# The last three work items of a mixture of experts kept on chip, summed in PSUM by row groups

## Chip, cores and metric

One Trainium2 chip, one core. The metric is the device time of one launch in microseconds, the median over runs of the same program.

## What is computed

One layer of a decoder trunk over 264 tokens: 256 prompt rows and 8 sample rows, each of 1024 channels. A token mixer (pooling and retention branches) is followed by a routed channel mixer, a residual and a final norm. The change touches the channel mixer's end:

```python
logits = xf @ w_router + b_router                  # 32 experts
top_val, top_idx = lax.top_k(logits, 4)            # 4 of 32 per token
comb = softmax(top_val) spread to 32 columns
for e in range(32):                                # every expert: 1024 -> 2 x 1024 -> 1024
    hh = xf @ w_expert_in[e] + b_expert_in[e]
    gate, lin = min(hh[:, :1024], 7), clip(hh[:, 1024:], -7, 7)
    act = (lin + 1) * gate * sigmoid(1.702 * gate)
    y = y + comb[:, e] * (act @ w_expert_out[e] + b_expert_out[e])
x = x + gate2(c) * y                               # gate2: one row for the prompt, one per sample
out = rmsnorm(x, final_norm_g)
```

All of it is float32; weights are read once, 12.6 MB per expert.

## The kernel before

The program is written engine by engine; each engine runs its own instructions in order and waits on semaphores. After the token mixer `xT` holds x transposed (channels on partitions), the router's results are turned into a list of **items**: an item is one expert with up to 32 of its tokens (`SLOTS`). There are at least 32 items and at most 65; their number is read from `cum_i` into a register, and with these inputs it is 49. Item numbers q run from 0 to 48. The experts' weights come in order on SyncE's queue, six chunks of 2 MB an expert (`expert(e, j)`: 0 to 3 the first layer, 4 and 5 the second) into six buffers; chunk j of the next expert is issued when `chunk_used[j]` says that the last item of this one has used it.

For item q TensorE runs, in this order: `biases(q)`, `hidden(0)`, `turn_hidden(q-1)`, `hidden(1)`, `outward(q-1)`, `gather(q+1)`, `hidden(2)`, `hidden(3)`, `turn_gathered(q+1)`, `pick(q+1)`. `gather` picks the item's 32 token rows by products with a one-hot matrix (`picked`) in four column groups, `pick` reads the slots' token numbers and weights. ScalarE's `squash` and VectorE's part (`make_act` after the change; written in the loop before) make the activation. `outward` writes the item's output as four pieces of 32 rows x 256 columns, one in each quadrant of PSUM bank 2. ScalarE's `take_outward` scales them by the token weights into `ostage`, 32 x 1024, by four operations. GpSimd's `scatter` adds these rows to `moe_rows` in HBM with an indirect accumulating DMA.

Behind the last item: `rows_turned_back` (TensorE) and `take_rows` (ScalarE) bring `xT` back to rows (`x1_rows`), the gates are spread over the tokens by products (L991, L993), SyncE waits for the last scatter and reloads all 264 rows of `moe_rows` (L496, `y_in`), VectorE multiplies by the gate and adds x (`add_rows`, L1557 and L1558), ScalarE squares with an accumulator (L1192), VectorE applies the final norm (L1568), SyncE stores three tiles (L500): prompt rows 0 to 127, 128 to 255 and the 8 samples.

Lines that the steps name: L922 `hidden`, L946 `outward`'s products, L937 its biases, L891 `gather`, L899 `pick`, L511 every transpose on TensorE, L915 `biases`, L1164 `take_outward`, L1688 the scatter, L1526 VectorE's `take_gathered`, L1673 the load of `g_final`, L999 ScalarE's first loads, L754 a plain projection by 128 x 128 weights.

Of the kernel before, what the change touches and what calls it, by code (L numbers as in the profile page):

```python
# [15 lines left out]
BF16 = mybir.dt.bfloat16  # L16
U32 = mybir.dt.uint32
I32 = mybir.dt.int32
# [43 lines left out]
SLOT_STEPS = 2  # L62
CHUNKS = 6
# [51 lines left out]
def trunk_kernel(nc, x_prompt, x_sample, c_prompt, c_sample, state_pool, state_ret, w_ada, b_ada, norm1_g, w_in,  # L115
# [7 lines left out]
    with ctx:  # L123
# [116 lines left out]
        x1_rows = new("x1_rows", [P, 3, D])  # L240
        gate_rows = new("gate_rows", [NB, D])
# [34 lines left out]
        y_out = [at(f"y_out{t}", [P, D], rows_at + 4096 * t) for t in range(3)]  # L276
        y_in = [at(f"y_in{t}", [P, D], ring_at + 4096 * t) for t in range(3)]
# [15 lines left out]
        def each(ap, n):  # L293

            return ap.unsqueeze(2).broadcast_to([ap.shape[0], ap.shape[1], n])

# [39 lines left out]
        x1_turned, x1_copied = sem("x1_turned"), sem("x1_copied")  # L336
# [20 lines left out]
        rows_in, gates_spread = [sem(f"rows_in{t}") for t in range(3)], sem("gates_spread")  # L357
        y_added, y_squared, y_ready, y_stored = sem("y_added"), sem("y_squared"), sem("y_ready"), sem("y_stored")
# [35 lines left out]
        def _(sp):  # L394
# [94 lines left out]
            items = sp.value_load(cum_i[0:1, E - 1:E], min_val=E, max_val=ITEMS)  # L489
            for j in range(2):  # L490
                sp.wait_ge(chunk_used[j], items)
                sp.sem_inc(paced, 1)
            sp.wait_ge(rows_free, items + 1)
            sp.sem_inc(paced, 1)
            for t, (t0, n) in enumerate(TILES):
                sp.dma_start(y_in[t][0:n], moe_rows[t0:t0 + n]).then_inc(rows_in[t], 16)  # L496
# [12 lines left out]
        def _(pe):  # L509
# [300 lines left out]
            pe.wait_ge(rows_back, 16 * 7)  # L810
# [45 lines left out]
            for t in range(3):  # L856
                mm = nc.tensor.matmul(ps[0:E, 1, COUNTS:COUNTS + 1], mask_h[:, t, :], ones_h[:, 0:1], start=(t == 0), stop=(t == 2))
            mm.then_inc(counted, 1)

            def ends_counted():  # L860
                pe.wait_ge(items_summed, 1)
                for last, table in ((False, "upper"), (True, "ident")):
                    nc.tensor.matmul(ps[:, 1, ENDS:ENDS + E], item_nb[:], const(table, E)[:, 0:E], start=not last, stop=last)
                for last, table in ((False, "upper"), (True, "ident")):
                    mm = nc.tensor.matmul(ps[0:E, 1, END:END + 1], const(table, E)[:, 0:E], item_nb[:, 0:1], start=not last, stop=last)
                mm.then_inc(counted, 1)

            def items_due():
                pe.wait_ge(dues_ready, 1)
                nc.tensor.matmul(ps[:, 5, P:P + ITEMS + 1], ones[0:E], item_due[:], start=True, stop=True)  # L870
                nc.tensor.matmul(ps[:, 5, 2 * P:2 * P + ITEMS + 1], item_nb[:], item_due[:], start=True, stop=True).then_inc(dues_summed, 1)

            def rows_turned_back(first, end):
                for g in range(first, end):
                    t, half = g // 2, g % 2
                    t0, n = TILES[t]
                    if g >= 3:
                        pe.wait_ge(x1_copied, g - 2)
                    for k in range(4):
                        mm = turn(ps[0:n, (1, 6, 7)[g % 3], k * P:(k + 1) * P], xT[:, 4 * half + k, t0:t0 + n])  # L880
                    mm.then_inc(x1_turned, 1)

            def gather(q, first=False):
                pe.wait_ge(picked_ready, 3 * q + 3)
                for t, (t0, n) in enumerate(TILES):
# [4 lines left out]
                    for g in range(SIDES):  # L890
                        mm = nc.tensor.matmul(side(6, g)[:, 0:QUARTER], picked[0:n, t, 0:SLOTS], rows[0:n, t, g * QUARTER:(g + 1) * QUARTER],  # L891
# [3 lines left out]
            def pick(q, e):  # L895
                pe.wait_ge(picked_ready, 3 * q + 3)
                for t in range(3):
                    values = slot_v[:, t, 0, :] if e is None else slot_v[:, t, bass.ds(e, 1), :].rearrange("p a b -> p (a b)")
                    mm = nc.tensor.matmul(ps[:, 5, 0:2], picked[:, t, :], values, start=(t == 0), stop=(t == 2))  # L899
# [832 lines left out]
```

## Time and profile before

| | us |
|---|---|
| median of 3 runs (1532.78 to 1533.7) | 1533.31 |
| the profiled execution's own time | 1529.73 |
| its span, first to last instruction | 1528.0 |
| TensorE busy in the span | 1259.7 (82%) |
| VectorE / ScalarE / GpSimd busy | 356.3 / 307.9 / 183.5 |

The profile is of one execution; its rows give times from the span's start. 534 MB moved in the span. The chain of work that ended last is made of TensorE for 56% of the span and of DMA for 40%.

### The profile page before, as it was taken

Reading aid. Unit: us, or ns where it says so; the run is one execution under the profiler, and the core shown is the slowest. Engines: PE = TensorE matmul, PEld = TensorE weight load, DVE = VectorE, ACT = ScalarE, POOL = GpSimd, SP = SyncE. Lnnn points to the kernel's source line nnn. Section 1 sums busy time; section 2 is a strip of 40 time slices with the busy share of each in tenths; the row PEclk is TensorE's granted clock in tenths of the full one; section 3 lists DMA queues with packets and bytes.
Section 4 is the critical chain, followed back from the end, with each engine's and each line's share of the span. In section 5 each row is a group of like instructions: output and inputs, shape, how many; then the busy total and the mean of one; then the engine's idle time right before and its main releaser. Section 6 shows DMA issues by size and latency. Waiting matters only on the chain.

```text
span 1528.0 us, 27699 instructions
## 1 busy us (share of the span) xinstructions
PE 1259.7 (82%) x10935; PEld 692.7 (45%) x10936; DVE 356.3 (23%) x756; ACT 307.9 (20%) x638; POOL 183.5 (12%) x300
## 2 busy tenths in 40 slices
PE   6999999999999789999954698496969666954694
PEld 3777887767887434444421243132423222421241
DVE  1023113333631322222211122121222112211123
ACT  3100122442100222222211122121212111211123
POOL 0240100100180001111000011000100000100010
PEclk9999999999999899999987699797989888987697
DMA  9876734999555388799999999999999999999994
GB/s 367 303 286 227 267 111 149 386 371 402 184 179 226 139 342 338 285 419 421 415 427 427 425 412 423 425 419 426 415 418 411 429 423 416 417 429 426 422 411 170
DMA packets 76681, 534.38 MB, mean 350 GB/s; under 512 B 6428, under 2 KB 7540, under 8 KB 49793
## 3 DMA queue, kind: packets, MB, share of 16 engines
q1 hardware_dynamic: 67330, 503.47, 80.5%
q0 software_dynamic: 8928, 29.54, 6.0%
q10 hardware_dynamic: 391, 0.93, 0.2%
q8 instruction: 22, 0.36, 0.1%
q14 instruction: 10, 0.08, 0.0%
HBM read 508.38 MB, written 28.09 MB: 351 GB/s over the span
## 4 chain that ended last, share of the span: by engine, by line
PE 56%; DMA 40%; DVE 2%; SPq 1%; issue 1%; ACT 0%; DVEq 0%; ACTq 0%; POOL 0%; POOLq 0%
DMA ring<-in_w_expert_in_dram 21%; PE ps L754 16%; PE ps L922 12%; DMA moe_ring<-in_w_expert_out_dram 11%; PE ps L946 9%; DMA moe_ring<-in_w_expert_in_dram 5%; PE ps L511 2%; PE ps L891 2%; PE ps L796 2%; PE ps L837 2%; PE ps L803 2%; PE ps L783 2%; DMA ring<-in_w_in_dram 1%; DMA ring<-in_w_ada_dram 1%; PE ps L558 1%; PE ps L637 1%
## 5 line engine op out<-in xcount | busy, mean ns | idle before, releaser
L922 PE MATMUL ps<-ring,xgT 128*32 128x512 f32 x2352 | 318.7, 664 | 179.0 <-DMA ring<-in_w_expert_in_dram 178.5
L754 PE MATMUL ps<-hT,ring 128*128 128x264 f32 x1152 | 268.8, 391 | 6.1 <-DMA ring<-in_w_in_dram 4.7
L754 PEld LDWEIGHTS ps<-hT,ring 128*128 128x128 f32 x1152 | 218.5, 192 | 59.4 <-issue 14.6
L922 PEld LDWEIGHTS ps<-ring,xgT 128*32 128x32 f32 x2352 | 66.2, 116 | 318.3 <-DMA ring<-in_w_expert_in_dram 185.5
L946 PE MATMUL ps<-moe_ring,actT 128*32 128x256 f32 x3136 | 181.7, 380 | 4.7 <-DMA moe_ring<-in_w_expert_out_dram 4.2
L1526 DVE TENSOR_TENSOR xg<-ps,sh_q 128x256 f32<-128x256 f32 x49 | 20.8, 425 | 554.9 <-PE ps L891 554.9
L1164 ACT ACTIVATE ostage<-ps,slots_w 32x256 f32<-32x256 f32 x196 | 91.6, 467 | 285.9 <-PE ps L946 284.1
L946 PEld LDWEIGHTS ps<-moe_ring,actT 128*32 128x32 f32 x3136 | 99.3, 110 | 86.1 <-issue 18.0
L922 PE MATMUL ps<-moe_ring,xgT 128*32 128x512 f32 x784 | 93.7, 595 | 21.3 <-DMA moe_ring<-in_w_expert_in_dram 21.3
L891 PE MATMUL ps<-rows,picked 128*32 128x256 f32 (+1 forms) x1200 | 81.8, 386 | 1.3 <-DVE picked L1481 1.3
L1156 ACT COPY actT<-ps 128x256 f32<-128x256 f32 x49 | 18.3, 373 | 306.7 <-PE ps L511 306.7
L1678 POOL CAST bias_sel<-ct 96x32 bf16 x49 | 10.2, 208 | 545.9 <-PE ps L922 290.5
L1536 DVE TENSOR_SCALAR glu_g<-ps 64x512 f32<-64x512 f32 x49 | 33.5, 683 | 178.8 <-PE ps L922 178.8
L1688 POOL DMA_INDIRECT moe_rows<-ostage,slot_u x49 | 65.7, 1342 | 35.4 <-issue 34.5
L1147 ACT COPY lin<-ps 64x512 f32<-64x512 f32 x49 | 28.5, 582 | 179.2 <-PE ps L922 179.2
L922 PEld LDWEIGHTS ps<-moe_ring,xgT 128*32 128x32 f32 x784 | 22.9, 109 | 87.2 <-DMA moe_ring<-in_w_expert_in_dram 45.0
L891 PEld LDWEIGHTS ps<-rows,picked 128*32 128x32 f32 (+1 forms) x1200 | 33.4, 108 | 39.6 <-issue 20.6
L511 PEld LDWEIGHTS ps<-ct,act 64*128 64x128 f32 x196 | 27.2, 211 | 52.9 <-issue 52.9
L1517 DVE TENSOR_SCALAR picked<-ct,item_base,rankm 128x128 f32<-128x128 f32 x147 | 42.2, 343 | 25.4 <-issue 25.4
L1683 POOL COPY slot_u<-slots_u 128x1 uint32 x49 | 9.1, 185 | 299.0 <-ACT ostage L1164 299.0
L1267 DVE COPY projT<-ps 128x264 f32<-128x264 f32 x20 | 8.7, 433 | 129.6 <-PE ps L754 129.5
L899 PEld LDWEIGHTS ps<-slot_v,picked 128*128 128x128 f32 x300 | 37.9, 193 | 2.0 <-issue 1.2
(285 smaller groups left out, 1135.3 us busy)
## 6 DMA issues: line engine op xcount, KB each, us to landing
ring<-in_w_expert_in_dram SPq DMA_DIRECT2D x96, 2048.0 KB, 12.3
moe_ring<-in_w_expert_out_dram SPq DMA_DIRECT2D x64, 2048.0 KB, 12.0
moe_ring<-in_w_expert_in_dram SPq DMA_DIRECT2D x32, 2048.0 KB
ring<-in_w_in_dram SPq DMA_DIRECT2D x18, 2048.0 KB, 12.1
ring<-in_w_ada_dram SPq DMA_DIRECT2D x12, 2048.0 KB, 8.7
ring<-in_state_ret_dram SPq DMA_DIRECT2D x8, 1024.0 KB, 10.8
vslot<-in_state_ret_dram SPq DMA_DIRECT2D x8, 1024.0 KB, 10.8
out_dram<-ring POOLq DMA_DIRECT2D x8, 1024.0 KB, 9.1
```

What stands on the lines that cost most here:

```text
L511: return nc.tensor.transpose(out, in_, ident[0:in_.shape[0], 0:in_.shape[0]])
L754: mm = nc.tensor.matmul(ps[:, j, 0:T], ring[s][:, k, j * P:(j + 1) * P], hT[:, k, :], start=(k == 0), stop=(k == KC - 1))
L783: mm = nc.tensor.matmul(ps[:, bank, 0:T], a[:, k, m * P:(m + 1) * P], projT[:, Q0 + k, :], start=(k == 0), stop=(k == KC - 1))
L796: mm = nc.tensor.matmul(ps[:, bank, 0:T], b0[:, k, m * P:(m + 1) * P], projT[:, V0 + k, :], start=(k == 0), stop=False)
L891: mm = nc.tensor.matmul(side(6, g)[:, 0:QUARTER], picked[0:n, t, 0:SLOTS], rows[0:n, t, g * QUARTER:(g + 1) * QUARTER], start=(t == 0), st ...
L899: mm = nc.tensor.matmul(ps[:, 5, 0:2], picked[:, t, :], values, start=(t == 0), stop=(t == 2))
L922: mm = nc.tensor.matmul(side(0, g), xgT[:, a, j * SLOTS:(j + 1) * SLOTS], w[:, a, g * COL:(g + 1) * COL], start=False, stop=(j == 3 and a ...
L946: mm = nc.tensor.matmul(side(2, g)[:, 0:QUARTER], actT[:, a, h * SLOTS:(h + 1) * SLOTS], w[:, a, g * QUARTER:(g + 1) * QUARTER], start=Fal ...
L1164: mv = nc.scalar.activation(ostage[:, g * QUARTER:(g + 1) * QUARTER], ps[side, 2, 0:QUARTER], ACT.Copy, scale=slots_w[side, bass.ds(q, 1)])
L1517: ts(picked[:, t, :], const("slot"), item_base[:, bass.ds(q, 1)], rankm[:, t, bass.ds(e, 1)], ALU.add, ALU.is_equal).then_inc(picked_ready, 1)
L1536: ts(glu_g[:], ps[0:2 * SLOTS, 0, :], LIMIT, None, ALU.min).then_inc(glu_ready, 1)
L1688: pool.indirect_dma_start(out=moe_rows, out_offset=bass.IndirectOffsetOnAxis(ap=slot_u[0:SLOTS, 0:1], axis=0), in_=ostage[:], in_offset=No ...
```

## The change

1. The last three items (`prev - 1`, `prev`, `prev + 1`, with `prev` = number of items - 2) are no longer scattered to HBM. ScalarE's `take_scaled` evicts such an item's output in one operation as it stands, 128 partitions (four groups of 32 slots) x 256 columns, into `out_rows`. VectorE multiplies it by the gates (`gate_outward`) and makes one-hot matrices of the slots' token numbers (`spread_slots`). TensorE's `combine` adds the 32 slots to their tokens: for each of two token tiles and each row group g of 32 partitions, a product of 32 x 128 by 32 x 256 into PSUM bank 4 + g, and one product for the sample rows.
2. Banks 4 to 7 hold the sum for the 256 prompt rows from item 24 (`BEGIN_AT`) on: `sums_begun` zeroes them and adds x from `xT` by 16 products with the identity. `gather`, `pick` and `turn_hidden` move to banks 1 and 3, the counts to bank 6.
3. The rows that the other items scattered are reloaded by ScalarE's queue: the 256 prompt rows behind its squash of item `prev`, the sample rows (four loads of 8 rows x 256 columns) behind its eviction of that item. VectorE multiplies by the gate row spread over 128 partitions, and `rows_added` adds them to the sum by eight products with the identity. SyncE has no reload any more.
4. The gates are loaded by GpSimd behind `routes_ready`: `gate_all` (one row to 128 partitions), four pieces `gate_side`, four pieces `gate_sample`.
5. At the end the squares and the final multiply read the sum in PSUM; `x1_rows`, `rows_turned_back`, `take_rows` and `add_rows` are gone. The sample rows have their own sum in SBUF (`sample_sum`), added to x in banks 0 and 1 behind the last item.

```diff
 @block.tensor
+            def sums_begun():
+                for g in range(SIDES):
+                    nc.tensor.matmul(ps[:, ACC + g, :], zero_h[:, 0:P], zero_h[:], start=True, stop=False)
+                    for t in range(2):
+                        for k in range(2):
+                            nc.tensor.matmul(ps[:, ACC + g, t * QUARTER + k * P:t * QUARTER + (k + 1) * P], xT[:, 2 * g + k, t * P:(t + 1) * P], ident, start=False, stop=False)
+            def rows_added():
+                pe.wait_ge(sum_fed, FED_ROWS)
+                for t in range(2):
+                    for g in range(SIDES):
+                        nc.tensor.matmul(ps[:, ACC + g, t * QUARTER:(t + 1) * QUARTER], ident, y_in[t][:, g * QUARTER:(g + 1) * QUARTER], start=False, stop=False)
+            def combine(i):
+                pe.wait_ge(sum_fed, FED_OUT[i])
+                for t in range(2):
+                    for g in range(SIDES):
+                        slots = slice(SLOTS * g, SLOTS * (g + 1))
+                        mm = nc.tensor.matmul(ps[:, ACC + g, t * QUARTER:(t + 1) * QUARTER], slot_rows[slots, t * P:(t + 1) * P], gated[slots], start=False, stop=(i == 2 and t == 1))
+                mm.then_inc(combined, 1)
+                nc.tensor.matmul(ps[0:SIDES * TS, 2, QUARTER:2 * QUARTER], slot_samples[:], out_rows[:], start=True, stop=True).then_inc(combined, 1)
...
-            with pe.Fori(1, items) as q:
+            def item(q, kept=False):
...
                 hidden(3, e)
+                if kept:
+                    combine(0)
                 turn_gathered(q + 1)
...
-            rows_turned_back(0, 3)
-            turn_hidden(items - 1)
-            outward(items - 1, last, True)
...
+            with pe.Fori(1, BEGIN_AT) as q:
+                item(q)
+            sums_begun()
+            with pe.Fori(BEGIN_AT, prev) as q:
+                item(q)
+            item(prev, True)
...
+            biases(prev + 1)
+            pe.wait_ge(xgT_ready, prev + 2)
+            hidden(0, last)
+            turn_hidden(prev)
+            hidden(1, last)
+            pe.wait_ge(sum_fed, FED_SAMPLES[0])
+            outward(prev, before)
+            hidden(2, last)
+            hidden(3, last)
+            rows_added()
+            combine(1)
+            turn_hidden(prev + 1)
+            pe.wait_ge(sum_fed, FED_SAMPLES[1])
+            outward(prev + 1, last)
...
+                nc.tensor.matmul(ps[0:TS, h, :], zero_h[:, 0:TS], zero_h[:], start=True, stop=False)
+            for k in range(KC):
+                nc.tensor.matmul(ps[0:TS, k // 4, (k % 4) * P:(k % 4 + 1) * P], xT[:, k, TP:T], ident, start=False, stop=False)
+            combine(2)
+            pe.wait_ge(sum_fed, FED_ALL)
+            for g in range(SIDES):
+                mm = nc.tensor.matmul(ps[0:TS, g // 2, (g % 2) * QUARTER:(g % 2 + 1) * QUARTER], ident[0:SIDES * TS, TS * g:TS * (g + 1)], sample_sum[:], start=False, stop=(g % 2 == 1))
 @block.scalar
+            take_hidden(prev - 1)
+            take_scaled(prev - 1)
+            squash(prev)
+            act_e.wait_ge(rows_free, prev)
+            act_e.wait_ge(xg_ready, prev + 2)
+            act_e.sem_inc(paced, 1)
+            for t in range(2):
+                act_e.dma_start(y_in[t][:], moe_rows[t * P:(t + 1) * P]).then_inc(rows_in, 16)
+            take_hidden(prev)
+            take_scaled(prev)
+            for g in range(SIDES):
+                act_e.dma_start(sample_rows[TS * g:TS * (g + 1)], moe_rows[TP:T, g * QUARTER:(g + 1) * QUARTER]).then_inc(rows_in, 16)
+            squash(prev + 1, True)
+            take_hidden(prev + 1)
+            take_scaled(prev + 1)
 @block.vector
+            spread_slots(prev - 1)
+            take_gathered(prev + 1)
+            dve.wait_ge(gates_in, 16 * 2 * SIDES)
+            gate_outward(prev - 1)
+            make_act(prev)
+            take_slots(prev + 1, bass.ds(prev + 1, 1))
+            add_samples(0)
+            dve.sem_inc(sum_fed, 1)
+            spread_slots(prev)
+            dve.wait_ge(late_in, 32)
+            dve.wait_ge(rows_in, 16 * (2 + SIDES))
+            for t in range(2):
+                tt(y_in[t][:], y_in[t][:], gate_all[:], ALU.mult).then_inc(sum_fed, 1)
+            gate_outward(prev)
+            make_act(prev + 1)
+            step(tt(sample_sum[:], sample_sum[:], sample_rows[:], ALU.add))
+            add_samples(1)
+            dve.sem_inc(sum_fed, 1)
+            spread_slots(prev + 1)
+            gate_outward(prev + 1)
...
+            add_samples(2)
+            tt(sample_sum[:], sample_sum[:], gate_sample[:], ALU.mult).then_inc(sum_fed, 1)
             variance(0)
             variance(1)
             finish_rows(0)
+            finish_rows(1)
             variance(2)
             finish_rows(2)
 @block.gpsimd
             pool.dma_start(g_final[:], final_norm_g.unsqueeze(0).broadcast_to([P, D])).then_inc(late_in, 16)
+            pool.dma_start(gate_all[:], kept_rows[1, 0:1].broadcast_to([P, D])).then_inc(late_in, 16)
+            for g in range(SIDES):
+                cols = slice(g * QUARTER, (g + 1) * QUARTER)
+                pool.dma_start(gate_side[SLOTS * g:SLOTS * (g + 1)], kept_rows[1, 0:1, cols].broadcast_to([SLOTS, QUARTER])).then_inc(gates_in, 16)
+                pool.dma_start(gate_sample[TS * g:TS * (g + 1)], kept_rows[1, 1:NB, cols]).then_inc(gates_in, 16)
```

ScalarE's order at the end stays: squares of tile 0 and 1, root 0, square of tile 2, roots 1 and 2.

## Rows read from the trace of the kernel before

**Rows 1.** The page, 40 equal slices of the span, DMA busy tenths.

```profile
DMA  9876734999555388799999999999999999999994
```

**Rows 2.** Stretches of the span: busy time of each engine, PEclk, DMA share, GB/s.

```profile
540.00:560.00 20.00, 16.42 (x202) 6.15 (x190) 4.30 (x11) 5.11 (x9) 2.05 (x4) 1.00 1.00 425
560.00:600.00 40.00, 39.20 (x484) 17.91 (x484) 11.22 (x29) 10.37 (x22) 3.99 (x9) 1.00 0.70 276
...
633.00:660.00 27.00, 25.77 (x320) 11.65 (x324) 7.76 (x20) 7.55 (x16) 2.09 (x5) 1.00 1.00 418
```

**Rows 3.** Timeline: start, us, engine, line, tiles, count, [idle before, releaser].

```profile
535.60 0.56 POOL L1673 DMA_DIRECT2D g_final<-in_final_norm_g_dram  x1 [13.05 <-DVEq L1511]
...
558.47 1.92 PE L922 MATMUL ps<-moe_ring,xgT 128*32 128x512 f32 x16 [1.31 <-DMA moe_ring<-in_w_expert_in_dram]
...
787.49 1.92 PE L922 MATMUL ps<-ring,xgT 128*32 128x512 f32 x16 [0.88 <-DMA ring<-in_w_expert_in_dram]
...
817.38 1.92 PE L922 MATMUL ps<-ring,xgT 128*32 128x512 f32 x16 [0.63 <-DMA ring<-in_w_expert_in_dram]
...
963.16 3.56 PE L922 MATMUL ps<-ring,xgT 128*32 128x512 f32 x16 [11.36 <-DMA ring<-in_w_expert_in_dram]
```

**Rows 4.** The chain that ended last, its end: start, us, what.

```profile
1487.28 14.10 DMA moe_ring<-in_w_expert_out_dram
1501.43 1.98 PE ps L946 x32
...
1507.17 3.41 DMA moe_rows<-ostage,slot_u
...
1510.72 3.28 DMA y_in<-moe_rows
...
1514.13 1.23 DVE y_out L1557
...
1524.44 1.27 DVE y_out L1568
```

**Rows 5.** Timeline of ScalarE and VectorE in the last 40 us.

```profile
1488.72 0.42 DVE L1526 TENSOR_TENSOR xg<-ps,sh_q 128x256 f32<-128x256 f32 x1 [6.58 <-PE ps L891]
...
1503.90 1.91 ACT L1164 ACTIVATE ostage<-ps,slots_w 32x256 f32<-32x256 f32 x4 [2.77 <-PE ps L946]
...
1521.46 1.06 ACT L1192 ACTIVATE y_sq<-y_out 8x1024 f32<-8x1024 f32 x1 [1.19 <-DVE y_out L1558]
1521.60 1.28 DVE L1568 SCALAR_TENSOR_TENSOR y_out<-y_out,small,g_final 128x1024 f32<-128x1024 f32 x1
```

**Rows 6.** Timeline of TensorE: products of 264 columns behind gaps, loads of weights.

```profile
331.94 5.34 PE L754 MATMUL ps<-hT,ring 128*128 128x264 f32 x16 [2.48 <-DMA ring<-in_w_in_dram]
...
353.53 3.83 PE L754 MATMUL ps<-hT,ring 128*128 128x264 f32 x16 [2.24 <-DMA ring<-in_w_in_dram]
...
1493.20 0.76 PEld L899 LDWEIGHTS ps<-slot_v,picked 128*128 128x128 f32 x6
```

**Rows 7.** Timeline of TensorE, items 47 and 48.

```profile
1483.59 3.64 PE L946 MATMUL ps<-moe_ring,actT 128*32 128x256 f32 x64
...
1491.12 1.92 PE L922 MATMUL ps<-moe_ring,xgT 128*32 128x512 f32 x16 [0.61 <-DMA moe_ring<-in_w_expert_in_dram]
...
1495.83 0.67 PE L511 MATMUL ps<-ct,act 64*128 64x64 f32 x4 [0.42 <-DVE act L1545]
...
1497.05 1.93 PE L946 MATMUL ps<-moe_ring,actT 128*32 128x256 f32 x32 [0.33 <-ACT actT L1156]
```

**Rows 8.** Issues of DMA, KB each, median us to landing; an issue of ScalarE's queue.

```profile
y_in<-moe_rows SPq DMA_DIRECT2D x2, 512.0 KB, 3.8
...
moe_rows<-ostage,slot_u POOLq DMA_INDIRECT x49, 7.5
...
sh_q<-kept_rows POOLq DMA_DIRECT2D x4, 32.0 KB, 5.8
...
1.69 0.89 ACTq L999 DMA_DIRECT2D rows<-in_norm_g_dram  x2
```

More of the change, by code:

```diff
@@ L869, in items_due @@
                 pe.wait_ge(dues_ready, 1)
[L870 to L881, printed above, removed]
+                nc.tensor.matmul(ps[:, 1, DUES:DUES + ITEMS + 1], ones[0:E], item_due[:], start=True, stop=True)
@@ L1149, in squash @@
                 act_e.sem_inc(hidden_taken, 1)
-                take_gathered(q + 1)
+                if not last:
+                    take_gathered(q + 1)
                 act_e.wait_ge(glu_ready, q + 1)
@@ L1545, in _ @@
                 tt(act[:], glu_l[:], glu_s[:], ALU.mult).then_inc(act_ready, 1)
-                take_slots(q + 1, bass.ds(q + 1, 1))
-            for j in range(2, CHUNKS):
-                dve.wait_ge(chunk_used[j], items)
-            step(nc.vector.memset(small[:, 2:5], 0.0))
-            dve.wait_ge(gates_spread, 1)
-            def add_rows(t):
-                n = TILES[t][1]
-                bank = 0 if t < 2 else 6
-                gates = ps[0:n, bank:bank + 2, :].rearrange("p b n -> p (b n)")
-                dve.wait_ge(rows_in[t], 16)
-                step(tt(y_out[t][0:n], y_in[t][0:n], gates, ALU.mult))
-                tt(y_out[t][0:n], y_out[t][0:n], x1_rows[0:n, t, :], ALU.add).then_inc(y_added, 1)
+            take_slots(0, slice(0, 1))
@@ new lines, in _, with spread_slots @@
+            with dve.Fori(0, prev) as q:
+                after = dve.value_load(item_i[0:1, bass.ds(q + 1, 1)], min_val=0, max_val=E - 1)
+                dve.wait_ge(slots_ready, q + 1)
+                choose(q + 1, after)
+                take_gathered(q + 1)
+                make_act(q)
+                take_slots(q + 1, bass.ds(q + 1, 1))
+            def spread_slots(q):
+                step(cp(slot_f[:], slots_u[:, bass.ds(q, 1)]))
+                for g in range(SIDES):
+                    side = slice(SLOTS * g, SLOTS * (g + 1))
+                    ts(slot_samples[side, TS * g:TS * (g + 1)], const("iota")[side, 0:TS], float(TP), slot_f[side], ALU.add, ALU.is_equal)
+                ts(slot_rows[:, 0:P], const("iota"), slot_f[:], None, ALU.is_equal)
+                ts(slot_rows[:, P:TP], const("iota"), float(P), slot_f[:], ALU.add, ALU.is_equal).then_inc(sum_fed, 1)
@@ new lines, in _ @@
+            choose(prev + 1, last)
+            step(nc.vector.memset(slot_samples[:], 0.0))
+            step(nc.vector.memset(sample_sum[:], 0.0))
+            step(nc.vector.memset(small[:, 2:5], 0.0))
+            spread_slots(prev - 1)
[6 more added lines that the diff above has]
+            dve.sem_inc(sum_fed, 1)
@@ L1697, in _ @@
             bias_column(bias_sel, second, bias_sel_ready)
-            with pool.Fori(1, items) as q:
+            with pool.Fori(1, prev) as q:
                 here = pool.value_load(item_i[0:1, bass.ds(q, 1)], min_val=0, max_val=E - 1)
```

170 lines of the change are left out of this document (93 added, 77 removed).

## Prediction

> **What bounds the kernel now.** I read the busy slices of the page first. From slice 18 on the DMA engines stand at 9 tenths without a break [rows 1], and over a stretch of it at a share of 1.00 and 418 GB/s [rows 2]: the experts' weights are streamed, and everything else has to fit beside them. That the stream, not its latency, is the limit is seen in two landings of the same chunk one expert apart: 787.49 and 817.38 us, 29.89 us for six chunks of 2.1 MB [rows 3], that is 4.98 us a chunk. The exception is the beginning: from 560 to 600 us the DMA share is 0.70 and TensorE is busy 39.2 of 40 us [rows 2], because the second and third expert have three items each. Between, in 540 to 560 us, DMA is at 1.00 again, and TensorE waits 1.31 us for a chunk at 558.47 [rows 2, 3].
>
> Then the chain of waits, at its end [rows 4]. The last weight chunk lands at 1501.4, its matmuls end at 1503.4, and from there to 1528.0 nothing streams: eviction, the scatter-add (3.41 us to land), the reload of the rows (3.28), six vector operations of 1.2 us, three last ones of 1.28, the store (from 1525.7 to 1528.0, 2.3 us). This tail is 24.6 us. Most of it is what the change goes for.
>
> **The tail, what becomes of it.** Counted from the end of the last expert matmul, T. ScalarE starts its eviction 0.49 us after T and needs 1.91 us for four 32-row pieces [rows 5]; after the change it is one operation on 128 partitions and 256 columns, a quarter, 0.48, so at T+1.0 it is done. VectorE's gating of the same size takes 0.42 [rows 5]: T+1.5. TensorE has its own work to do first: eight products of 128 columns and two cheap bf16 ones, some 2.1 us (estimate: 16 passes over 264 columns take 3.83 us [rows 6], so eight of 128 take 1.86), so the last sum by row groups starts at T+2.2. It is a new kind of operation, priced next, 2.1 us: T+4.3, and with a hand-over of 0.4 ScalarE squares the first tile at T+4.8. A square takes 1.06 [rows 5], with its accumulator read 1.2; the second ends at T+7.1. From the end of the third square (1521.46 + 1.06 = 1522.5) to its final multiply (1524.44) there are 1.9 us, 1.28 of them another multiply [rows 4, 5]: 0.6 for variance, root, reciprocal and hand-overs. The first final multiply (1.28 [rows 5]) runs T+7.7 to T+9.0. Meanwhile the sample rows go through a product of their own (0.4), VectorE (two operations and hand-overs, 1.2), TensorE (four products of 256 columns, 1.8) and a square, T+9.3; only behind that square stands the root of tile 1, so its final multiply is T+10.0 to 11.3; then variance, root, reciprocal (0.8) and the third multiply, T+13.4. The store adds 2.3: T+15.7. The scatter, the reload, the wait for it and five operations of 1.2 us are gone: 24.6 - 15.7 = **8.9 us off**.
>
> **The sum by row groups.** No matmul in the trace lets four row groups of 32 write four banks, so I bound it. Above: one after the other, eight products of 256 columns are 3.7 us [rows 6]. Below: four side by side, the time of two, 0.93. Between stands the weight load: every product needs two loads of 128 columns, and six loads of 128 columns took 0.76 us, 0.127 each [rows 6]; 16 of them are 2.0. I take 2.1, plus 0.4 for the sample product behind it: 2.5 per sum, bounds 1.4 and 4.1. The Trainium skill (TensorE: Matmul & The Clock Gate, section on packing small matmuls) gives four row tiles a measured 3.07 times; by that the eight would take 1.2 us, each sum 1.6, and the whole would come out 2.7 us lower, which no row here can show.
>
> **What is added to the stream.** (a) Behind `routes_ready` GpSimd now issues `gate_all` (0.52 MB) and eight pieces of gates (0.16 MB), beside `g_final`. They fall into the stretch at share 1.00 and 425 GB/s [rows 2], before the chunk that TensorE waits for at 558.47 [rows 3]: 0.69 MB / 425 GB/s = 1.6 us, with the small packets 1.8. Behind it TensorE is the bound until the stream saturates for good, so nothing gives this back: **+1.8 us** at the end (bounds 1.0 and 2.5). GpSimd's `bias_sel` comes later by nine issues (that of `g_final` took 0.56 us [rows 3], so some 5 us); its use is in item 1, behind a gather, and I price that at nothing. (b) The two reloads of 0.5 MB now run inside the stream: 1.05 MB / 418 GB/s = 2.5 us on the last chunk; two scatters of 0.13 MB, each read and written, leave it, about -1.0. The last chunk then lands at 1501.4 + 1.8 + 1.5 = 1504.7. The Trainium skill (DMA: Bandwidth & Descriptors, "Issuing engines are not separate DMA queues") says that ScalarE's queue runs on the same 16 engines and interleaves; a share of 1.00 beside a scatter queue agrees. By that rule alone T would move 3.3 us, and the change would save 5.6.
>
> **What is put ahead of the last item's matmuls.** The stream is not what T hangs on afterwards. Items 46, 47, 48 are kept (`prev` is 47). TensorE is in order, and VectorE waits with `rows_in` for all six reloads ahead of `make_act` of item 48. In times of the profile before:
> - The outward matmuls of item 47 end at 1483.59 + 3.64 = 1487.2 [rows 7]. `combine(0)` stands ahead of them, 2.5: 1489.7. The chunks that they release have slack: the last one waited in the queue for most of the 14.1 us that it took [rows 4].
> - Eviction: 1490.7. Then ScalarE issues four loads of sample rows; an issue of its queue took 0.44 [rows 8], the last starts at 1492.1.
> - Landing: scatter 7.5 us, `sh_q` 5.8, the 512 KB reload on an idle chip 3.8 [rows 8]. A load of 8 KB on a hardware queue beside the stream is nearest to the last, 4.0 (bounds 2.3 and 7.5): 1496.1. The two large reloads, issued near 1482, have landed by then.
> - Two multiplications of 1.22 on VectorE [rows 4]: 1498.6. `rows_added`, eight products of 256 columns, 3.7: 1502.4. `combine(1)`, 2.5: 1504.9.
> - `turn_hidden(48)` to the first outward matmul took 1497.05 - 1495.83 = 1.22, and the outward matmuls of an item 3.64 [rows 7]: T = 1509.8, against 1503.4. **+6.4 us.** `make_act(48)` (2.8 us from the last hidden product at 1491.12 + 1.92 to the turn [rows 7], now from 1499 on) is hidden under `rows_added` and `combine(1)`. What goes in return (the gather of an item 49 and the turned-back rows) stood in slack, ahead of a wait for a chunk [rows 7].
>
> What I price at nothing: `sums_begun` (16 products and four cheap ones, 5 to 8 us) ahead of item 24, because TensorE was idle 11.36 us there [rows 3], which is cover enough; `combine(0)` for the stream; the moved PSUM banks; `spread_slots` on VectorE, which sits idle in the loop. If the cover at item 24 were gone it would cost its 5 to 8 us.
>
> **Sum.** -8.9 + 1.8 + 6.4 = -0.7 us. The profiled execution's span is 1528.0 and its time 1529.73; the median of the runs is 1533.31, 3.6 above it. A difference carries over: 1532.6.
>
> **Rivals.**
> 1. *The reload and the sums are cheap.* Sample rows land in 2.3 us (-1.7) and a sum takes 1.4 to 1.8 us (about -0.9, three times). T moves by less than 3 us beyond (a): -5 to -6, about **1528**. For it: small load, hardware queue. Against it: the weight loads [rows 6]. The floor is stream-bound, T at 1504.7 + 1.98, tail 14.6: -6.7.
> 2. *Row groups run one after the other.* Each sum 4.1, three of them on the path, +4.8: **1537.4**. It decides when a sum takes over 3.3 us. Nothing in the trace excludes it; the column groups of `outward` do run side by side (64 records in 3.64 us [rows 7]), which speaks against it.
> 3. *TensorE's clock falls in the gap ahead of `rows_added`.* TensorE ends `hidden(3)` near 1495 (chunk 3 came at 1491.12 [rows 7], and 2 us later now) and waits until 1498.6, 3.6 us. In the profile a gap of 2.48 us was followed by 16 records in 5.34 us, one of 2.24 us by 3.83 [rows 6], so a gap of this length can bring the level of 1.2 GHz. Cost 1.5 us for one short stretch, +0.8 in all, **1534**; if it lasts through the outward matmuls, 8 us, **1540**.
> 4. *The gates' loads don't delay the start*, because they land behind the chunk waited for: -2.5 instead of -0.7, **1531**.
>
> **Chances.** My forecast, with rival 4 and the mild form of 3, 0.42; rival 1, 0.34; rival 2, 0.10; the long form of 3 or a landing of 7.5 us (+3.5), 0.14. The range takes in rival 1 and the two slower ones in part: 1526.5 to 1538; the forecast's own range is 1530.5 to 1535. What a measurement of this kernel can tell from no change is about 0.2%, 3.07 us. Faster than that 0.35, within it 0.41, slower 0.24.
>
> **What would show it.** Right: the distance from the last outward matmul to the end near 15.7 us; the last chunk landing 3 us later; TensorE idle ahead of the products of `y_in` with VectorE's multiply as releaser, and that one waiting for `sample_rows`; 1.5 to 2 us more wait at the second expert's chunk; a sum of 16 records in about 2.1 us. Wrong: TensorE waiting for weights, not for VectorE, in the last item; a sum near 1 or near 3.7 us; item 24 starting its matmuls late.

## The result, and the profile after

| | before | after |
|---|---|---|
| median (range, runs), us | 1532.18 (1530.28 to 1533.7, 6) | 1538.35 (1533.83 to 1541.32, 6) |
| profiled execution: time / span | 1529.73 / 1528.0 | 1539.21 / 1537.4 |
| TensorE busy in the span | 1259.7 | 1273.3 |

The ratio of the times is 1.0034, interval 1.0021 to 1.0046: the change makes the kernel 0.3% slower. It was forecast at 1532.6, 5.7 us too low, and the time lies just outside the range.

The chain of waits of the changed kernel, its end (start, us, what), answers to [rows 4]:

```profile
1477.72 1.93 PE ps L972 x32
1481.08 3.57 PE ps L950 x32
...
1496.83 12.22 DMA sample_rows<-moe_rows
...
1511.56 5.73 PE ps L900 x16
```

No weight chunk ends the chain any more. The four loads of 8 KB of sample rows land 12.22 us after the last of them is issued, and `rows_added` (the products of `y_in`, L900) stands behind them. The timeline there (start, us, engine, line, tiles, count, [idle before, releaser]) answers to [rows 5, 7]:

```profile
1484.58 1.15 PE L907 MATMUL ps<-gated,slot_rows 32*128 32x256 f32 x16
1485.65 0.62 PE L909 MATMUL ps<-out_rows,slot_samples 128*32 128x256 f32 x2
...
1491.73 3.64 PE L972 MATMUL ps<-moe_ring,actT 128*32 128x256 f32 x64
...
1495.62 1.53 ACTq L1246 DMA_DIRECT2D sample_rows<-moe_rows  x4
...
1500.58 1.93 PE L950 MATMUL ps<-moe_ring,xgT 128*32 128x512 f32 x16 [3.50 <-DMA moe_ring<-in_w_expert_in_dram]
...
1509.15 2.36 DVE L1649 TENSOR_TENSOR y_in<-y_in,gate_all 128x1024 f32<-128x1024 f32 x2 [18.35 <-DMA sample_rows<-moe_rows]
...
1511.56 5.73 PE L900 MATMUL ps<-y_in,ct 128*128 128x256 f32 x16 [9.05 <-DVE y_in L1649]
...
1520.00 3.66 PE L972 MATMUL ps<-moe_ring,actT 128*32 128x256 f32 x64 [0.16 <-ACT actT L1209]
...
1525.75 1.15 PE L907 MATMUL ps<-gated,slot_rows 32*128 32x256 f32 x16
...
1526.96 1.02 ACT L1254 ACTIVATE y_sq<-ps 128x1024 f32<-128x1024 f32 x1 [1.08 <-PE ps L907]
```

The last outward matmuls (the second layer of item 48, L972) end at 1523.66, and 13.7 us later the span ends, against 24.6 before: the tail gives 10.9 us. But those matmuls end 20.3 us later than the 1503.4 of before. TensorE stands idle for 9.05 us ahead of L900, and VectorE, which releases it, has waited 18.35 us for the sample rows. The sum by row groups is cheap: 1.15 us and 0.62.

Stretches of the gap (busy us of PE, PEld, DVE, ACT and POOL, PEclk, DMA share, GB/s):

```profile
1500.00:1503.00 3.00, 1.93 (x16) 0.42 (x16) 0.00 (x0) 0.42 (x1) 0.00 (x0) 1.00 1.04 440
1503.00:1506.00 3.00, 0.00 (x0) 0.00 (x0) 0.00 (x0) 0.16 (x1) 0.00 (x0) 0.91 0.99 418
1506.00:1509.00 3.00, 0.00 (x0) 0.00 (x0) 0.00 (x0) 0.00 (x0) 0.00 (x0) 0.50 0.78 329
1509.00:1512.00 3.00, 0.44 (x1) 0.44 (x2) 2.85 (x4) 0.00 (x0) 0.00 (x0) 0.50 0.04 16
1512.00:1518.00 6.00, 6.00 (x32) 4.67 (x31) 2.47 (x5) 0.63 (x1) 0.00 (x0) 0.69 0.00 0
```

Two things are seen. The DMA engines are full until 1506, so the small loads ran against the weights; and while TensorE is idle its granted clock falls to 0.50, the 1.2 GHz level, so that L900 starts slow and takes 5.73 us.

The queues of the changed kernel from 1490 to 1504 (packets, MB, share of 16 engines; q1 is SyncE's, q10 ScalarE's):

```profile
q1 hardware_dynamic: 341, 4.88, 82.0%
q10 hardware_dynamic: 313, 1.06, 18.8%
```

Nearly as many packets went by on one queue as on the other, but a packet of the weights holds 14.3 KB on average and one of the reload 3.4 KB (its rows are of 4 KB). So the reload gets 76 KB a us of 426, and its 1.05 MB take 14 us, not the 2.5 us of its bytes alone. The Trainium skill states the rule (DMA: Bandwidth & Descriptors, Queues, rings and completion order): each engine goes round the queues it has work for, a packet at a time. The counts agree.

The start of the expert stage, changed kernel, answers to [rows 3]:

```profile
562.68 3.04 PE L950 MATMUL ps<-moe_ring,xgT 128*32 128x512 f32 x16 [3.74 <-DMA moe_ring<-in_w_expert_in_dram]
...
793.67 1.92 PE L950 MATMUL ps<-ring,xgT 128*32 128x512 f32 x16 [0.75 <-DMA ring<-in_w_expert_in_dram]
```

The wait is 3.74 us where it was 1.31, the products behind it run partly at the lower clock (3.04), and 230 us later the chunk comes 6.2 us late. Of that 1.9 us stood already ahead of the routes, and the place varies: the cast of `mask_h` just before them lay between 520.2 and 524.3 us in the fifteen profiles of this study, with no order by kernel.

### The profile page after: what moved, and what is told of

Same layout as the page of the kernel before. It is cut to its first block, busy times and chain, and to the rows that moved or that the text cites. A ratio compares the mean times of both kernels' runs of the same rounds, so it can differ in the third digit from the quotient of the medians.

```text
span 1537.4 us, 27762 instructions
## 1 busy us (share of the span) xinstructions
PE 1273.3 (83%) x11002; PEld 703.2 (46%) x11004; DVE 357.2 (23%) x779; ACT 300.4 (20%) x622; POOL 183.0 (12%) x301
## 4 chain that ended last, share of the span: by engine, by line
PE 58%; DMA 38%; DVE 1%; SPq 1%; issue 1%; ACT 0%; DVEq 0%; ACTq 0%
DMA ring<-in_w_expert_in_dram 19%; PE ps L770 16%; PE ps L950 13%; PE ps L972 9%; DMA moe_ring<-in_w_expert_in_dram 8%; DMA moe_ring<-in_w_expert_out_dram 7%; PE ps L527 2%; PE ps L919 2%; PE ps L812 2%; PE ps L853 2%; PE ps L819 2%; PE ps L799 2%; DMA ring<-in_w_in_dram 1%; DMA ring<-in_w_ada_dram 1%; PE ps L574 1%; PE ps L653 1%
## 5 line engine op out<-in xcount | busy, mean ns | idle before, releaser
L972 PE MATMUL ps<-moe_ring,actT 128*32 128x256 f32 x3136 | 181.9, 381 | 3.4 <-DMA moe_ring<-in_w_expert_out_dram 3.3
L1217 ACT ACTIVATE ostage<-ps,slots_w 32x256 f32<-32x256 f32 x184 | 86.0, 468 | 272.3 <-PE ps L972 270.6
L972 PEld LDWEIGHTS ps<-moe_ring,actT 128*32 128x32 f32 x3136 | 99.9, 111 | 85.4 <-issue 18.9
L1778 POOL CAST bias_sel<-ct 96x32 bf16 x48 | 10.1, 211 | 531.3 <-PE ps L950 297.2
L1787 POOL DMA_INDIRECT moe_rows<-ostage,slot_u x46 | 61.4, 1336 | 33.3 <-issue 33.3
L1118 ACT ACTIVATE outer<-ps,projT 128x512 f32<-128x512 f32 x64 | 38.7, 695 | 0.0
## 6 DMA issues: line engine op xcount, KB each, us to landing
ring<-in_w_expert_in_dram SPq DMA_DIRECT2D x96, 2048.0 KB, 12.2
```

The lines of the kernel that those rows point to most:

```text
L972: mm = nc.tensor.matmul(side(2, g)[:, 0:QUARTER], actT[:, a, h * SLOTS:(h + 1) * SLOTS], w[:, a, g * QUARTER:(g + 1) * QUARTER], start=Fal ...
L1118: nc.scalar.activation(outer[:, n % 2, c, :], ps[:, 4 + n % 2, :], ACT.Copy, scale=projT[:, K0 + 2 * h + c, TP + b:TP + b + 1]).then_inc(o ...
L1217: mv = nc.scalar.activation(ostage[:, g * QUARTER:(g + 1) * QUARTER], ps[side, 2, 0:QUARTER], ACT.Copy, scale=slots_w[side, bass.ds(q, 1)])
L1787: pool.indirect_dma_start(out=moe_rows, out_offset=bass.IndirectOffsetOnAxis(ap=slot_u[0:SLOTS, 0:1], axis=0), in_=ostage[:], in_offset=No ...
```

## The experiments

Ratios are to the kernel before, with their 95% intervals. The five sets of runs are each beside their own runs of it (its medians 1532.2 to 1533.1).

**1. Two waits in place of one.** The sample loads get a semaphore of their own.

```diff
-                act_e.dma_start(sample_rows[...], moe_rows[TP:T, ...]).then_inc(rows_in, 16)
+                act_e.dma_start(sample_rows[...], moe_rows[TP:T, ...]).then_inc(samples_in, 16)
@@ vector
-            dve.wait_ge(rows_in, 16 * (2 + SIDES))
+            dve.wait_ge(rows_in, 16 * 2)
...
+            dve.wait_ge(samples_in, 16 * SIDES)
             step(tt(sample_sum[:], sample_sum[:], sample_rows[:], ALU.add))
```

> The changed kernel with a semaphore of its own for the four loads of sample rows: VectorE waits for the two large reloads ahead of their multiplication, and for the sample rows only ahead of adding them. Theory A (the large reloads themselves are slow: on ScalarE's queue they move packets of one row, 4 KB, in turn with the weights' packets of 16 KB, so they get about a fifth of the engines, and the sample rows stand behind them): the large ones land 16 us or more after their issue, the multiplication starts only 1 to 3 us earlier, time 0 to 3 us under the changed kernel (1535 to 1538). Theory B (only the small loads have a long latency beside the stream): the large ones land within 6 us of their issue, the multiplication starts before 1500 us, time 8 us lower (about 1530).

1534.12 us, ratio 1.0006 [0.9995, 1.0017], which takes 4.3 us off the 1.0034 of the change. Its chain:

```profile
1484.23 16.95 DMA y_in<-moe_rows
...
1503.69 6.50 PE ps L900 x16
```

The large reload itself takes 16.95 us, as theory A has it and against theory B. It has not landed when the sample rows are asked for (1492.61): they stand behind a slow transfer in their queue. The multiplications start at 1501.28 instead of 1509.15; 3.0 of these 7.9 us are the earlier place of the stage in this profile (item 46's second outward half starts at 1474.70 and not 1477.72). The 4.9 that are left are more than the 1 to 3 that A expected, and so is the gain.

**2. All six reloads ahead of the squash.** Experiment 1, and the sample rows, then the prompt rows, issued ahead of `squash(prev)`.

```diff
-            squash(prev)
             act_e.wait_ge(rows_free, prev)
             ...
+            for g in range(SIDES):
+                act_e.dma_start(sample_rows[...], moe_rows[TP:T, ...]).then_inc(samples_in, 16)
             for t in range(2):
                 act_e.dma_start(y_in[t][:], moe_rows[t * P:(t + 1) * P]).then_inc(rows_in, 16)
+            squash(prev)
```

> As the run with two waits, and all six reloads issued ahead of ScalarE's squash of item 47 instead of behind it, the sample rows first. Theory A: issue some 5.5 us earlier, landing 5 us earlier, time 5 to 7 us under the changed kernel (1531 to 1533), the large reloads still take 15 us or more. Theory B: landing within 6 us, nothing waits for it, time as in the run with two waits under B.

1530.5 us, ratio 0.9986 [0.9974, 0.9998]. Asked for 2.7 us sooner than in experiment 1, the rows land after 18.73 us, so 0.9 us sooner; counted from item 46's matmuls it is 3.8 and 2.1 us. L900 takes 5.52 us instead of 6.50. Together that is the 3.1 us between the two ratios, whose intervals just overlap.

**3. The rows' products last.** `rows_added` and the two multiplications go behind `combine(1)` and `make_act(48)`; TensorE runs the outward matmuls of item 48 first. The edit is made in the changed kernel, with its one wait.

```diff
             hidden(3, last)
-            rows_added()
             combine(1)
             ...
             outward(prev + 1, last)
+            rows_added()
@@ vector: the wait for rows_in and the two multiplications stand behind spread_slots(prev + 1)
```

> The changed kernel with the reloads taken off the last item's way: VectorE makes the activation of item 48 and its samples' sum ahead of the wait for the reloads, TensorE adds the reloaded rows behind the last outward product. All loads as in the changed kernel. If what the change lost is the wait of the last item behind the reloads, the last outward product ends at about 1509 instead of 1523.7 and the end comes 7 to 9 us earlier (1529 to 1531). If the weights' landing were the bound, nothing moves (1538).

1531.07 us, ratio 0.9993 [0.9979, 1.0007].

```profile
1507.98 1.93 PE L972 MATMUL ps<-moe_ring,actT 128*32 128x256 f32 x32 [2.77 <-DMA moe_ring<-in_w_expert_out_dram]
1509.84 3.72 PE L900 MATMUL ps<-y_in,ct 128*128 128x256 f32 x16
```

By the ratios that is 6.3 us under the change, where 7 to 9 were expected. Now the weights are what the last item waits for, as part (b) of the forecast had it, and `rows_added` takes 3.72 us, the forecast's price. The size of (b) was off: from item 46's second outward half to the last chunk's products there are 33.4 us here (1474.56 to 1507.98), 30.4 before (1470.99 to 1501.43), so the added transfers cost the last chunk 3.0 us and not 1.5. Experiments 8, 9 and 13 have 33.7, 33.6 and 32.9.

**4. The gates' loads later.** The nine loads stand behind the scatter of item 3.

```diff
-            pool.dma_start(gate_all[:], ...)      # and the eight pieces
...
+            with pool.Fori(1, 5) as q:
+                work(q)
+            pool.dma_start(gate_all[:], ...)      # and the eight pieces
+            with pool.Fori(5, prev) as q:
+                work(q)
```

> The changed kernel with the nine loads of gates moved from the start of the expert stage behind GpSimd's scatter of item 3, where the DMA share was 0.67 to 0.70. Theory C (they delay the second expert's chunks, TensorE's wait of 3.7 us there halves its clock, and nothing gives that back): 3 to 4 us under the changed kernel (1534 to 1535.5). The prediction's term: 1.8 us. Rival (the shift of the whole stage comes from elsewhere, code or chance): 0.

1533.93 us, ratio 1.0013 [1.0002, 1.0024]: 3.2 us off. TensorE no longer waits for chunk 3 of the second expert. To get rid of the chance ahead of the routes, count from the cast of `mask_h` to the second half of item 46's outward matmuls: 953.5 to 955.6 us, median 954.0, in the nine profiles whose gates load there; 950.0 to 951.5, median 950.5, in the four where they load later (951.0 in this one; the other three, experiments 8, 9 and 13, have further edits and move `g_final` too). So the gates' loads cost about 3.5 us (forecast 1.8; 3.2 by the ratios). The profile of the kernel before has 949.1, but it is one only, and that of experiment 11, the same kernel with one load moved and no change in time, has 951.3: that the changed kernel's profile stands 4.9 us behind it may be in part chance.

**5. The changed kernel once more,** with no edit.

> The changed kernel itself once more, beside the others of this call. Theory A: ratio to before 1.001 to 1.004, the sample rows land 20 us or more after the first large reload's issue, 12 us after their own. If the first result was an outlier: ratio 1.000.

1539.21 us, ratio 1.0036 [1.002, 1.0052]; the sample rows took 11.96 us to land.

**6. Half rows.** Experiment 2 with `y_in` reloaded in four pieces of half rows: the same bytes in pieces of 2 KB.

```diff
             for t in range(2):
-                act_e.dma_start(y_in[t][:], moe_rows[t * P:(t + 1) * P]).then_inc(rows_in, 16)
+                for h in range(2):
+                    cols = slice(h * COL, (h + 1) * COL)
+                    act_e.dma_start(y_in[t][:, cols], moe_rows[t * P:(t + 1) * P, cols]).then_inc(rows_in, 16)
```

> The run issued early with each large reload cut into two loads of half rows: the same bytes in packets of 2 KB instead of 4. Theory A (ScalarE's queue and the weights' queue take turns by packet, 2 KB against 16): the rate beside the stream halves, so the last reload doesn't land before the weights' stream ends, 24 us or more after issue instead of 18.7; time 3 to 5 us over the run issued early (about 1534). Rival (the engines are shared by bytes, or the latency is fixed): landing within 1 us of before, time the same (1530.5).

1540.59 us, ratio 1.0054 [1.0033, 1.0075], 10 us above experiment 2 (3 to 5 expected). Its chain, and its queues from 1484 to 1508:

```profile
1483.03 25.38 DMA y_in<-moe_rows
...
1510.91 6.73 PE ps L900 x16
```

```profile
q1 hardware_dynamic: 570, 8.21, 81.0%
q10 hardware_dynamic: 588, 1.05, 11.6%
```

Again the two counts are alike, the packet of the reload is halved to 1.8 KB, and the same 1.05 MB take 6.7 us more to land. Bytes and queue are those of experiment 2; the pieces differ, and with four issues instead of two the last starts 1.5 us later. Counted from item 46, the rows land 8.3 us later than in experiment 2, and L900 behind the longer gap takes 6.73 us instead of 5.52: 9.5 of the 10 us. That the share of a queue goes by the size of its packets is shown by this run.

**7. The reload on SyncE's queue.** Experiment 1 with `y_in` issued by SyncE ahead of chunk 4 of the last expert.

```diff
+                    if e == E - 1 and j == 4:
+                        ...                          # waits for rows_free and xg_ready
+                        for t in range(2):
+                            sp.dma_start(y_in[t][:], moe_rows[t * P:(t + 1) * P]).then_inc(rows_in, 16)
                     sp.wait_ge(chunk_used[j], due)
                     expert(e, j)
```

> The run with two waits, but the two large reloads on SyncE's queue, ahead of chunk 4 of the last expert, instead of on ScalarE's. Theory A: in one queue they take turns with nothing, so they move at the full rate: the two land within 3 us of each other's start behind chunk 3, and are there 11 to 14 us after issue, most of it the chunks queued ahead; TensorE's wait for VectorE ahead of the reloaded rows goes from 4.7 us to under 3.5. Chunk 3 is not delayed. Time 1 to 3 us under the run with two waits (1531 to 1533). Rival (reading rows just accumulated is slow in itself): landing 17 us after issue as on ScalarE's queue.

1529.71 us, ratio 0.9976 [0.9962, 0.9989], 4.6 us under experiment 1, more than the 1 to 3 expected. The rows still take 14.39 us, because they wait behind the chunk of 2.1 MB that was asked for ahead of them in the same queue: from 1487 to 1495 only 18 of the 226 packets that pass hold under 8 KB, from 1495 to 1500 it is 308 of 374, and the rows land 2.9 us after that chunk (1498.5 and 1501.4). The two don't take turns. TensorE waits less for both, 1.19 us ahead of `hidden(3)` (3.03 in experiment 1) and 3.43 ahead of the rows' products (4.66), and L900's counterpart L909 takes 5.41 us instead of 6.50: 4.2 of the 4.6 us.

```profile
1487.03 14.39 DMA y_in<-moe_rows
...
1503.93 5.41 PE ps L909 x16
```

**8. Experiments 2 and 3 together, and later loads.** The edits of 2 and 3, and:

```diff
+            with pool.Fori(1, 5) as q:
+                work(q)
+            pool.dma_start(g_final[:], ...)       # and gate_all and the eight pieces
+            with pool.Fori(5, prev) as q:
+                work(q)
```

> Candidate: all reloads issued ahead of ScalarE's squash of item 47, the rows added behind the last outward product, the gates' loads and that of g_final moved behind the scatter of item 3. The edits touch different places (start, landing, TensorE's order): 1.5 to 3 us from the start, 6 from the order, at most 2 more from the landing: 1524 to 1527, ratio 0.995 to 0.997. If the weights' last landing is what is left, the order and the early issue don't add up and it stays near 1528.

1526.61 us, ratio 0.996 [0.9945, 0.9975], within what was expected.

**9. SyncE's queue with the order and later loads.** The edits of 7 and 3, and the one shown in 8.

> What was measured alone so far is put together: the 256 rows reloaded on SyncE's queue ahead of chunk 4 of the last expert, sample rows with a semaphore of their own, the rows' products behind the last outward matmuls, the gates' and g_final's loads behind the scatter of item 3. If the three gains are separate (reload on SyncE's queue -8.6 us against the change, order about -5 against two semaphores alone where the multiply was the last to come, late gates' loads about -4), the products of the last item wait for its weights and not for VectorE, and the time is 1522 to 1526. Rival: once the rows are out of the path the queue no longer matters, since only the weights' landing does, and 0.5 MB twice in the weights' own queue puts the last chunks 2.5 us back; then it is no better than the version of the three edits with ScalarE's queue, 1526.6, within 1 us.

1526.64 us, ratio 0.9956 [0.9939, 0.9973]. The rival is right: once the rows are off the path, no difference between the two queues is seen. TensorE waits for weights in both halves of the last outward matmuls, and these run at the lower clock (3.64 us for 32, where [rows 7] has 1.93):

```profile
1502.52 3.64 PE L981 MATMUL ps<-moe_ring,actT 128*32 128x256 f32 x32 [2.30 <-DMA moe_ring<-in_w_expert_out_dram]
...
1507.27 3.64 PE L981 MATMUL ps<-moe_ring,actT 128*32 128x256 f32 x32 [1.10 <-DMA moe_ring<-in_w_expert_out_dram]
```

**10. No large reload.** GpSimd writes zeros into `y_in` behind the last gather instead; the scattered items' sum is missing from the output.

```diff
-            for t in range(2):
-                act_e.dma_start(y_in[t][:], moe_rows[t * P:(t + 1) * P]).then_inc(rows_in, 16)
@@ gpsimd, last
+            pool.wait_ge(xg_ready, prev + 2)
+            for t in range(2):
+                nc.gpsimd.memset(y_in[t][:], 0.0).then_inc(rows_in, 16)
```

> Part of the computation is left out: the 256 prompt rows are not reloaded, GpSimd writes zeros into y_in behind the last gather instead, so the output lacks the scattered items' sum. What is left is the four loads of 8 KB of sample rows beside the stream, whose landing the prediction set at 4.0 us (bounds 2.3 and 7.5), and with them the place of every later step. Theory (the sample rows stood behind the large load in the same queue): they land in under 7 us, VectorE's multiply runs near 1501 instead of 1509, the rows' products near 1503.5, the time is 1528 to 1532 and the forecast's other terms hold. Rival (a load on ScalarE's queue beside a full stream is slow by itself, whatever stands ahead): landing over 9 us, the time over 1534.

1534.42 us, ratio 1.0017 [1.0002, 1.0031]. Its chain:

```profile
1496.89 7.43 DMA sample_rows<-moe_rows
...
1506.83 6.60 PE ps L900 x16
```

The landing falls between the two expectations, under 7 and over 9. With nothing ahead of them in their queue, four loads of 8 KB still take 7.43 us beside the full stream; why so long stays open. So the 12.22 us of the change are 7.4 without the large reload and 4.8 that it adds. The time lies 2.6 us (by ratio) under the change and not the 6 to 10 that I expected. The multiplications start at 1504.41 and not near 1501, which a landing under 7 us from an issue at 1496.9 would hardly have allowed either; and the clock fell here too (0.50 from 1503 to 1506), so that L900 takes 6.60 us, 0.9 more than in the changed kernel. In the profile, whose stage stands at the same place, the end comes 3.8 us sooner: 4.7 less 0.9.

**11. The kernel before with `g_final` later**, behind the scatter of item 3.

```diff
-            pool.dma_start(g_final[:], ...)
+            with pool.Fori(1, 5) as q:
+                work(q)
+            pool.dma_start(g_final[:], ...)
+            with pool.Fori(5, items) as q:
+                work(q)
```

> The kernel before, with its one load of g_final (0.5 MB written) moved behind the scatter of item 3. If what is issued behind the routes delays the chunk that the second expert waits for, byte for byte, this one gains 0.5 MB / 425 GB/s = 1.2 us, up to 2: 1530.5 to 1531.5 beside 1532.4. Rival: the wait at that chunk is set by other things (the landing spread by chance, the stream's own 5 us a chunk), and nothing is seen: within 0.5 us of the kernel before.

1531.48 us, ratio 1.0 [0.9991, 1.001]: nothing is seen of one load of 0.5 MB, where its bytes would be worth 1.2 us. TensorE doesn't wait for the chunk at 558.47 [rows 3] any more, and waits for later ones instead.

**12. TensorE kept busy.** The changed kernel with 36 products of zeros in the gap.

```diff
+            def keep_warm(n):
+                for i in range(n):
+                    nc.tensor.matmul(ps[:, ACC + i % SIDES, :], zero_h[:, 0:P], zero_h[:], start=False, stop=False)
             hidden(3, last)
+            keep_warm(36)
             rows_added()
```

> The changed kernel with 36 bf16 products of zeros (128 x 512 each, some 0.21 us) behind the last hidden chunk of item 48, so that TensorE is not idle while VectorE waits for the sample rows. Theory (the idle stretch of 9 us costs the clock, and rows_added ran at 1.2 GHz): the granted clock stays at 1.00 through 1506 to 1518 us, the 16 records of rows_added take 3.7 us instead of 5.7, and the time is 2.0 us under the changed kernel's 1538.4, ratio about 1.002; the landing of the sample rows, near 12 us, stays the releaser. Rival (the products of y_in are slow for another reason, such as reading y_in while DMA and VectorE write beside it): they still take over 5 us, and nothing is gained.

1536.81 us, ratio 1.0022 [1.001, 1.0035]. Stretches of it, and its L900:

```profile
1506.00:1509.00 3.00, 3.00 (x16) 1.36 (x14) 0.00 (x0) 0.00 (x0) 0.00 (x0) 1.00 0.80 337
1509.00:1512.00 3.00, 3.00 (x16) 1.35 (x15) 2.73 (x4) 0.00 (x0) 0.00 (x0) 1.00 0.05 22
```

```profile
1512.14 3.62 PE L904 MATMUL ps<-y_in,ct 128*128 128x256 f32 x16
```

The clock is at 1.00 from 1506 on, and the products take 3.62 us instead of 5.73, as the theory said. That is 2.1 us; since the 36 products hold L900 up to 1512.14 (1511.56 in the changed kernel), 1.5 are left at the end of the span, and 1.8 in the times by the ratios, with overlapping intervals.

**13. Experiment 9 with 19 such products** around the last outward matmuls.

```diff
             combine(1)
+            keep_warm(4)
             turn_hidden(prev + 1)
@@ outward(prev + 1, last)
                 for h in range(2):
+                    keep_warm((10, 5)[h])
                     pe.wait_ge(moe_loaded[4 + h], e * 16 + 16)
```

> The version with the reload on SyncE's queue, the rows' products last and the late gates' loads (1526.6 us), with 19 of the same products of zeros around the last outward matmuls: 4 behind the sum of item 47, 10 ahead of the wait for chunk 4, 5 ahead of that for chunk 5. If the clock is what made the last 32 outward products take 3.64 instead of 1.93 us, the end comes 1.7 us sooner, 1524.5 to 1525.5. Rival: the dummies hold up turn_hidden and the products behind a landed chunk by as much as the clock gives back, and it stays at 1526 to 1527.

1525.68 us, ratio 0.9962 [0.9947, 0.9976]. The last 32 outward products take 1.93 us instead of 3.64, but by the ratios the time is that of experiment 9 (0.9962 and 0.9956): a gain can't be told. 0.4% under the kernel before is the best found.

## Why the prediction was wrong

Its steps, in times of the profiled execution (the forecast's with its +1.8 of the start):

| step | forecast | measured | off by |
|---|---|---|---|
| start, as seen at item 46 (1470.99 to 1477.72) | +1.8 | +6.7 | +4.9 |
| from there to the last sample load's issue | ends at 1493.9 | ends at 1496.8 | -2.0 (+2.9 with the start) |
| they land | 4.0 | 12.2 | +8.2 |
| two multiplications, hand-overs | 2.4 | 2.5 | +0.1 |
| `rows_added` | 3.7 | 5.7 | +2.0 |
| `combine(1)` and turn | 3.7 | 2.7 | -1.0 |
| outward | 3.6 | 3.7 | 0 |
| tail | 15.7 | 13.7 | -2.0 |
| span | 1527.3 | 1537.4 | +10.1 |

The medians moved less than this one execution, 5.2 us by the ratio against 9.4 of the spans: part of the +6.7 is chance (1.9 ahead of the routes). Of the -2.0 in the second step, 0.8 is the cheaper `combine(0)` and 0.9 that the four loads are issued from 1495.62 on, beside the eviction and not behind it.

**The step that failed** is the landing, "4.0 (bounds 2.3 and 7.5)", with the sentence behind it: "The two large reloads, issued near 1482, have landed by then." They had not. I priced them by their bytes, 2.5 us, for what they cost the stream, and never for how long they take themselves. In the stream they take 17 us (experiment 1), and the sample rows stand behind them. Of the 8.2 us, 4.8 are this (experiment 10); the other 3.4 are the choice of the nearest row: 3.8 us of `y_in` [rows 8] came from an idle chip. The load lasts 7.4 us beside the stream (experiment 10), my upper bound.

**The stream as the floor.** That the transfer is hidden, since ScalarE's queue "interleaves", was true of the sum of bytes only, and the term (b) for the last chunk was 3.0 us and not 1.5 (experiment 3). The sentence of the Trainium skill that the prediction drew on (DMA: Bandwidth & Descriptors, "Issuing engines are not separate DMA queues") says that the queues share the engines, not in what ratio; experiment 6 shows the ratio.

**The start.** Rival 4 is refuted: the gates' loads do delay the start. But the term is 3.5 us (experiment 4), and its bytes give 1.8. Why it is twice that is open. The longer wait also brings chunk 3's products partly to the lower clock (3.04 us instead of 1.92), and so in eight of the nine profiles; yet experiment 2, where they take 1.92, has the longest way to item 46 of all, 955.6. And that bytes set the term isn't shown either: the 0.5 MB of experiment 11 gave nothing.

**Rival 3**, the clock in the gap, happened in its mild form, at 2.0 us (1.5 forecast): the gap was 9 us and not 3.6. The outward matmuls behind it ran at full clock (3.66), so the long form didn't. Experiment 12 shows the cause. The sum of the forecast left it out.

**Rival 2** is refuted, and part of rival 1 came true: a sum takes 1.15 + 0.62 us, some 1.7 and not 2.5, so the four row groups do run side by side. The weight loads that I held against it took 0.74 us for 16 of 32 rows, not 2.0, and ran beside the products. Four products of 32 rows in one row group (L1045) took 1.89 us in the same profile, so it is the four groups, not the fewer rows, that make the sum cheap. The Trainium skill (TensorE: Matmul & The Clock Gate, packing small matmuls) would have given 1.6, and the trace agrees with it. Of the 2.0 us between the tail's 13.7 and 15.7, 1.5 stand ahead of the first square, which starts 3.3 us behind the end of the outward matmuls (1526.96) where I had 4.8: 1.0 is the sum (1.15 us for 2.1), the rest the hand-over.

**What held:** `sums_begun` ahead of item 24 cost nothing that is seen: it took some 4.5 us (forecast 5 to 8), and TensorE's idle time there shrank from 11.36 to 7.36 us; `rows_added` is 3.7 us at the full clock; the multiplications; VectorE's multiply is TensorE's releaser and waits for `sample_rows`.

## What to carry to other kernels

A transfer put beside a saturated stream has two prices: its bytes, which the stream pays, and its own duration. On a queue of its own, that goes by its share of the turns, and so by the size of its pieces against the stream's; on the stream's queue, by what was asked for ahead of it. Ask the second for whoever waits for it, and take no landing time from an idle stretch. Put what waits for such a load last in TensorE's order: here that alone was worth 6 us (1.0034 to 0.9993), and with it no difference between the queues was left (1526.61 and 1526.64 us).

## What the runs showed of the hardware that was not expected

- Two queues that both have work pass as many packets each: 341 and 313 in 14 us, with 14.3 KB and 3.4 KB in one. Halving the reload's pieces took its landing from 18.7 to 25.4 us.
- Four loads of 8 KB took 7.4 us beside a stream at share 1.00, with nothing else in their queue.
- Four products of 32 rows in four row groups, each into a bank of its own: 8 of 256 columns (16 records) in 1.15 us, where products of 128 rows take 3.7.
